# The gate rows of a matrix-memory layer made beside the projection and the scan

## The edit

- After item 21 of the projection TensorE turns the gates (two banks), after item 23 ScalarE copies them to SBUF, and after items 24 and 25 VectorE makes the cumulative sums and their difference from the input gates.
- In the ssd scan VectorE makes the running maxima and what follows from them, one piece after each of the eight units, in buffers that are no longer read.
- The prepare stage is gone. The heads' stage begins by turning these rows to columns. ScalarE copies or exponentiates the columns. The keys are turned into four PSUM banks, and VectorE scales them from the banks into SBUF, where before ScalarE copied them and VectorE scaled them in place.
- TensorE makes the scores of heads 0 and 1 before their states; the group sums of squares come between the two states. The group roots on ScalarE come ahead of the first kept outputs, and VectorE's head loop waits for them. VectorE's low part of a weight tile comes after the weights of heads 0 and 1.

The diff, cut to its core (the lines of the prepare stage that are taken out are in the functions above):

```diff
@@ -2511,6 +2515,21 @@
         tri = (mat("upto"), mat("from_"))
         tri_mask = (mat("mask_upto"), mat("mask_from"))
         mixed = u32[:, 0::2, :]
+
+        flat_pair = lambda v: v.rearrange("p (a b) -> p a b", a=2)
+        IG = BB = flat_pair(xs_tok[0:ML_HEADS, 0, 512:1024])
+        LF = MX = NM = xbc[0:ML_HEADS, 8:10, :]
+        FC = FL = flat_pair(const[0:ML_HEADS, len(CONSTS) * P:len(CONSTS) * P + 2 * S])
+        kwr = flat_pair(const[0:ML_HEADS, len(CONSTS) * P + 2 * S:CONST_W])
+        SI = Arena(GATES_AT).take(2, P)[0:ML_HEADS]
+        nm_high = sb("nm_high", [P, 2, S], F32R, at=rstd_at)
+        nm_low = sb("nm_low", [P, 2, S], F32R, at=arena_at + 4 * 8 * S)
+        ml = sb("ml", [P, 8])
+
+        def in_time(v, d, t):
+
+            part = v[:, d, t * P:(t + 1) * P]
+            return part if d == 0 else part[:, ::-1]
 
         class ScanInputs:
...
@@ -2571,7 +2590,18 @@
                                 r = 32 * (d * ST + t)
                                 mm = pe.matmul(ps[r:r + 32, 7, 0:P], dta[:, t, :], tri[d], start=True, stop=True)
                         mm.then_inc(sums_made.sem, 1)
+                    if g == 21:
+                        pe.wait_ge(gates_logged.sem, gates_logged.at(1))
+                        pe.wait_ge(rows_blocked.sem, rows_blocked.at(1))
+                        pe.wait_ge(b_copied.sem, b_copied.at(1))
+                        for bank, at in ((4, 32), (7, 48)):
+                            for d in range(2):
+                                for t in range(ST):
+                                    tr = pe.transpose(ps[0:ML_HEADS, bank, (d * ST + t) * P:(d * ST + t + 1) * P],
+                                                      gate_x[:, t, at + d * ML_HEADS:at + (d + 1) * ML_HEADS], ident)
+                            tr.then_inc(gates_turned.sem, 1)
                     if g == 24:
+                        pe.wait_ge(gates_copied.sem, gates_copied.at(2))
                         pe.wait_ge(b_copied.sem, b_copied.at(1))
@@ -2618,6 +2648,11 @@
                         act.activation(w_end[:, :, :], w_end[:, :, :], ACT.Exp).then_inc(ends_made.sem, 1)
                         act.wait_ge(rows_blocked.sem, rows_blocked.at(1))
                         act.activation(sums_high[:, :, :], sums_blocked, ACT.Copy).then_inc(rows_rounded.sem, 1)
+                    if g == 23:
+                        act.wait_ge(x_ended.sem, x_ended.at(2))
+                        for n, to, bank in ((0, IG, 4), (1, LF, 7)):
+                            act.wait_ge(gates_turned.sem, gates_turned.at(n + 1))
+                            act.activation(to.rearrange("p a b -> p (a b)"), ps[0:ML_HEADS, bank, :], ACT.Copy).then_inc(gates_copied.sem, 1)
                     if g == 25:
                         for n in range(4):
@@ -2709,6 +2744,13 @@
                         dve.wait_ge(x_made.sem, x_made.at(4))
                         dve.wait_ge(x_ended.sem, x_ended.at(2))
                         dve.tensor_copy(cbt, ps[:, 5, :]).then_inc(cb_copied.sem, 1)
+                    if g in (24, 25):
+                        d = g - 24
+                        dve.wait_ge(gates_copied.sem, gates_copied.at(2))
+                        for t in range(ST):
+                            link(dve.tensor_tensor_scan(in_time(FC, d, t), ones[0:ML_HEADS, :], in_time(LF, d, t), 0.0, ALU.mult, ALU.add))
+                    if g == 25:
+                        link(dve.tensor_tensor(BB, IG, FC, ALU.subtract))
                 return then
 
...
@@ -2813,6 +2855,41 @@
 
                 @block.vector
                 def _(dve):
+                    link = lambda ins: dve_chain.link(dve, ins)
+
+                    def first_maxima(d):
+                        t = FIRST[d]
+                        b = in_time(BB, d, t)
+                        end = t * P + (P - 1 if d == 0 else 0)
+                        link(dve.tensor_tensor_scan(in_time(MX, d, t), b, b, 0.0, ALU.max, ALU.max))
+                        link(dve.tensor_tensor(ml[0:ML_HEADS, d:d + 1], FC[:, d, end:end + 1], MX[:, d, end:end + 1], ALU.add))
+
+                    def second_maxima(d):
+                        t = FIRST[d]
+                        end = t * P + (P - 1 if d == 0 else 0)
+                        dve.tensor_scalar(kwr[:, d, :], BB[:, d, t * P:(t + 1) * P], MX[:, d, end:end + 1], None, ALU.subtract)
+                        b = in_time(BB, d, 1 - t)
+                        link(dve.tensor_tensor_scan(in_time(MX, d, 1 - t), b, b, ml[0:ML_HEADS, d:d + 1], ALU.max, ALU.max))
+
+                    def gate_rows(i):
+
+                        if i in (0, 2):
+                            first_maxima(i // 2)
+                        if i in (1, 3):
+                            second_maxima(i // 2)
+                        if i == 4:
+                            link(dve.tensor_scalar(NM, MX, -1.0, None, ALU.mult))
+                            dve.tensor_copy(nm_high[0:ML_HEADS, :, :], NM).then_inc(rows_high.sem, 1)
+                        if i == 5:
+                            for d in range(2):
+                                t = 1 - FIRST[d]
+                                dve.tensor_scalar(SI[:, d, :], NM[:, d, t * P:(t + 1) * P], ml[0:ML_HEADS, d:d + 1], None, ALU.add)
+                        if i == 6:
+                            link(dve.tensor_tensor(FL, NM, FC, ALU.subtract))
+                        if i == 7:
+                            dve.wait_ge(rows_high.sem, rows_high.at(1))
+                            dve.tensor_tensor(nm_low[0:ML_HEADS, :, :], NM, nm_high[0:ML_HEADS, :, :], ALU.subtract)
+
                     w.low(dve, 0)
                     for i in range(n + 1):
@@ -2840,6 +2917,8 @@
                                 dve.wait_ge(dve_free.sem, dve_free.at(j + 1))
                                 x = mixed[:, 2 * q:2 * q + 2, :]
                                 dve.tensor_tensor(x, x, z[:, 2 * q:2 * q + 2, :], ALU.mult).then_inc(z_gated.sem, 1)
+                        gate_rows(i)
+            rows_high.passed(1)
             z_gated.passed(KD // 2)
             pe_step.passed(n)
             act_step.passed(n)
...
+        def mlstm(w):
+
 
 
             H8 = ML_HEADS
+            SCORES, SPREAD, STATE, SPARE, OUT = (0, 1), (2, 3), 4, 5, 6
+            KEYS = (STATE, OUT, OUT + 1, SPARE)
             with stage() as block:
                 @block.tensor
                 def _(pe):
-                    for kind, at in ((0, 32), (1, 48)):
+                    def turned_rows():
+                        small = ident[0:H8, 0:H8]
                         for d in range(2):
                             for t in range(ST):
-                                tr = pe.transpose(ps[0:H8, kind, (d * ST + t) * P:(d * ST + t + 1) * P],
-                                                  gate_x[:, t, at + d * H8:at + (d + 1) * H8], ident)
-                        tr.then_inc(pe_step.sem, 1)
-                    for t in range(ST):
-                        for q in range(2):
-                            for m in range(4):
-                                tr = pe.transpose(ps[:, 2 + 2 * t + q, m * P:(m + 1) * P], mk[:, 4 * q + m, t * P:(t + 1) * P], ident)
-                            tr.then_inc(pe_step.sem, 1)
-                    for g in range(2):
-                        for k in range(4 * g, 4 * g + 4):
-                            mm = pe.matmul(ps[:, 7, g * S:(g + 1) * S], ones, gated_sq[:, k, :], start=(k % 4 == 0), stop=(k % 4 == 3))
+                                pe.transpose(ps[:, SPARE, (d * ST + t) * H8:(d * ST + t + 1) * H8], BB[:, d, t * P:(t + 1) * P], small)
+                        for d in range(2):
+                            pe.transpose(ps[:, SPARE, (4 + d) * H8:(5 + d) * H8], kwr[:, d, :], small)
+                            pe.transpose(ps[:, SPARE, (6 + d) * H8:(7 + d) * H8], SI[:, d, :], small)
+                        for t in range(ST):
+                            for d in range(2):
+                                slot = 8 + 2 * t + (d != t)
+                                tr = pe.transpose(ps[:, SPARE, slot * H8:(slot + 1) * H8], FL[:, d, t * P:(t + 1) * P], small)
+                        tr.then_inc(rows_turned.sem, 1)
+
+                    def turned_keys(n):
+                        t, q = n // 2, n % 2
+                        for m in range(4):
+                            tr = pe.transpose(ps[:, KEYS[n], m * P:(m + 1) * P], mk[:, 4 * q + m, t * P:(t + 1) * P], ident)
+                        tr.then_inc(token_keys_turned.sem, 1)
+
+                    def group_sums():
+                        for g in range(2):
+                            for k in range(4 * g, 4 * g + 4):
+                                mm = pe.matmul(ps[:, SPARE, g * S:(g + 1) * S], ones, gated_sq[:, k, :], start=(k % 4 == 0), stop=(k % 4 == 3))
                         mm.then_inc(gated_summed.sem, 1)
...
                         sel = sel_r[0:H8, hh:hh + 1].broadcast_to([H8, P])
```

(107 more changed lines are left out.)

## What the kernel has to compute

```python
def _mlstm_scan(q, k, v, ig, lf):
    ...
    fc = jnp.cumsum(lf..., axis=2)              # per chunk
    a = f_end[:, :, None] - fc + ig
    m_loc = jnp.max(a, axis=2)
    kw = k * jnp.exp(a - m_loc[:, :, None])[..., None]
    c_loc = jnp.einsum('bclhk,bclhv->cbhkv', kw, v)
    ...
    dmat = jnp.where(_lower_tri(l), fc_t[..., :, None] - fc_t[..., None, :] + ig_t[..., None, :], -jnp.inf)
    m_inter = fc_t + jnp.transpose(m_st, (1, 2, 0))[..., None]
    m_t = jnp.maximum(m_inter, jnp.max(dmat, axis=-1))
    wmat = jnp.einsum('bclhk,bcshk->bhcls', q, k) * jnp.exp(dmat - m_t[..., None])
    s_inter = jnp.exp(m_inter - m_t)
    num = wmat @ v + s_inter * (q @ c_st)
    ...
ig = gates[:, :, 0] + ig_bias
lf = jax.nn.log_sigmoid(gates[:, :, 1] + fg_bias)
hm = _bidirectional(_mlstm_scan, (q, k, v, ig[:, :, 0], lf[:, :, 0]), (q, k, v, ig[:, :, 1], lf[:, :, 1]))
y = _head_rmsnorm(y * jax.nn.silu(z), ssd_norm, SSD_GROUPS)      # the ssd mixer's output
```

## Where the time went without the edit

| before | value |
|---|---|
| time, median of 3 runs | 2787.6 us (2784.79 to 2788.59) |
| profiled execution, its own time | 2788.45 us |
| profiled execution, span | 2786.4 us |
| TensorE matmul busy | 2635.1 us (95% of the span) |
| TensorE weight load busy | 2261.7 us (81%) |
| VectorE busy | 1557.7 us (56%) |
| ScalarE busy | 1187.4 us (43%) |

### Profiler output for the unedited kernel

The page is one execution under the profiler, slowest core; times in us unless marked ns, Lnnn a source line. Parts: engine busy times, 40 slices in busy tenths (PEclk is TensorE's granted clock), DMA queues, the critical chain, the costliest instruction groups (busy, mean ns, idle before and its releaser), DMA issues. The chain is left out here.

```text
span 2786.4 us, 38989 instructions
## 1 busy us (share of the span) xinstructions
PE 2635.1 (95%) x16103; PEld 2261.7 (81%) x16103; DVE 1557.7 (56%) x2174; ACT 1187.4 (43%) x1636; POOL 112.6 (4%) x174
## 2 busy tenths in 40 slices
PE   5999999999999998999999989989977899898999
PEld 3777786876777786888887889989966899888998
DVE  4777526455777625222336564457555576565674
ACT  4222226444422225322236454444555565453664
POOL 1111300000011000000200000000000000000000
PEclk8999999999999999999999999999998999899999
DMA  8766532212566422232432235534511455331453
GB/s 287 238 222 209 156 105 63 61 61 83 179 217 214 175 106 91 76 105 90 115 106 61 87 96 181 181 137 155 180 33 54 129 181 181 123 137 62 159 174 120
DMA packets 248076, 375.50 MB, mean 135 GB/s; under 512 B 9820, under 2 KB 188568, under 8 KB 247936
## 3 DMA queue, kind: packets, MB, share of 16 engines
q1 hardware_dynamic: 228592, 300.56, 32.4%
q0 software_dynamic: 18768, 70.85, 7.9%
q10 hardware_dynamic: 576, 2.10, 0.2%
HBM read 372.34 MB, written 1.16 MB: 134 GB/s over the span
## 5 line engine op out<-in xcount | busy, mean ns | idle before, releaser
L494 PE MATMUL ps<-uh,wh 128*128 128x256 f32 (+1 forms) x4128 | 1385.1, 336 | 55.3 <-DVE ul L897 35.2
L495 PE MATMUL ps<-ul,wh 128*128 128x256 f32 (+1 forms) x4128 | 1369.0, 332 | 0.0
L496 PE MATMUL ps<-uh,wl 128*128 128x256 f32 (+1 forms) x4128 | 1368.4, 331 | 0.0
L494 PEld LDWEIGHTS ps<-uh,wh 128*128 128x128 f32 x4128 | 795.1, 193 | 169.5 <-issue 54.9
L496 PEld LDWEIGHTS ps<-uh,wl 128*128 128x128 f32 x4128 | 795.3, 193 | 71.5
L495 PEld LDWEIGHTS ps<-ul,wh 128*128 128x128 f32 x4128 | 795.9, 193 | 68.3 <-issue 0.7
L485 DVE TENSOR_TENSOR wl<-ring,wh 128x2048 fp32r<-128x2048 f32 x210 | 477.4, 2274 | 486.3 <-ACT wh L480 383.1
L480 ACT ACTIVATE wh<-ring 128x2048 fp32r<-128x2048 f32 x156 | 298.6, 1915 | 723.3 <-PE ps L496 711.2
L1229 DVE TENSOR_TENSOR wl<-ring,wh 128x2048 fp32r<-128x2048 f32 x66 | 151.3, 2293 | 300.4 <-ACT uh L1247 281.6
L763 DVE SCALAR_TENSOR_TENSOR arena<-arena,act_c 128x384 f32<-128x384 f32 x420 | 228.7, 613 | 86.8 <-DMA arena<-in_w_ada_dram 86.5
L1226 ACT ACTIVATE wh<-ring 128x2048 fp32r<-128x2048 f32 x66 | 126.4, 1915 | 335.6 <-PE ps L496 335.6
(11 more groups left out here) (365 smaller groups left out, 2210.9 us busy)
## 6 DMA issues: line engine op xcount, KB each, us to landing
ring<-in_ffn_wi_dram SPq DMA_DIRECT2D x88, 1024.0 KB, 7.5
arena<-in_w_ada_dram POOLq DMA_DIRECT2D x84, 768.0 KB, 5.1
ring<-in_ffn_w_up_dram SPq DMA_DIRECT2D x44, 1024.0 KB, 6.9
ring<-in_ffn_wo_dram SPq DMA_DIRECT2D x20, 2048.0 KB, 7.8
ring<-in_ab_w_in_dram SPq DMA_DIRECT2D x13, 2048.0 KB, 7.8
ring<-in_ffn_w_down_dram SPq DMA_DIRECT2D x10, 2048.0 KB, 7.6
ring<-in_c_w_in_dram SPq DMA_DIRECT2D x6, 2048.0 KB, 8.0
ring<-in_w_in_dram SPq DMA_DIRECT2D x20, 512.0 KB, 6.6
```

Source lines behind the costliest of these rows:

```text
L494: pe.matmul(to, sh, mh, start=start and n == 0, stop=False)
L495: pe.matmul(to, sh, ml, start=False, stop=False)
L496: mm = pe.matmul(to, sl, mh, start=False, stop=stop and last)
```

## A guess before measuring

Where the change acts, a chain of small steps across engines was taken as the bound, not TensorE. Saved 9.0 us, less 1.0 for gates' transposes and 0.5 for scan hold-ups, gives 7.5 us: 2780 us, range 2774.5 to 2785.

## Timing with the edit

Change in run time: -0.37%.

The kernel after takes 2776.6 us (median of 7 runs, 2773.09 to 2778.23) against 2786.9 us before (median of 7 runs, 2783.47 to 2788.59). The ratio is 0.9963, with a 95% interval of 0.9953 to 0.9973, so 10.2 us are gained, and between 7.5 and 13.1 us by the interval.

A forecast was written before the change was run, and what follows sets the result against it.

The forecast's parts named there:

- What is left is nearly TensorE's own work: Stretch from prepare stage's first transposes to first kept outputs: without the rows, about 14.6 us against 23.6, saving 9 us.
- three of its terms: In the stretch's sum: about 1 us back from the clock, some 2 us of later first-output work, 1.5 us roots wait.
- The clock gives back about 1 us: In the stretch before the first kept outputs: a better clock takes about 1 us off TensorE's work.
- a second term: In the stretch's sum: some 2 us of TensorE work for the first outputs that followed the 21.5 us window.
- The group roots delay the first kept outputs by 1.5 us: In the heads' stage: group roots stand ahead of the first kept outputs, for an estimated 1.5 us of wait.
- the other two terms: In the stretch's sum: about 1 us back from a better clock, and some 2 us for first outputs after the window.
- The gates' transposes cost 1.0 us in the projection: In the projection, where TensorE is full: the gates' transposes add 1.03 us.
- The rows in the scan hold it up by 0.5 us: In the scan: about 5 us of rows fit VectorE's 13.8 us free; some pieces delay products, perhaps 0.5 us in all.
- the other side of the forecast: Rows land on the scan's path, sums delay projection's end, sums and roots delay outputs: about 2791 us; slower chance 0.04.
- The keys' scaling hides: In the heads' stage: the key scaling from the banks hides behind the scores of head 1.

## Afterwards

### Why the prediction was right

The forecast was 2780 us, with a range of 2774.5 to 2785 us and 0.70 for a gain over 0.2%. Measured are 2776.6 us and a ratio of 0.9963. The time fell by 10.2 us where 7.5 us were forecast.

**Main cause.** VectorE's serial chain over the gate rows (cumulative sums, running maxima and what follows from them, on 8 partitions) stood between the scan and the first head with TensorE waiting for it, and the change moved it into time that VectorE had free. The stretch from TensorE's first work after the scan to the first kept outputs of head 0 fell from 23.6 to 13.5 us. With the rows alone put back into the stage, and everything else as after the change, the kernel took 2787.2 us against 2786.0 us of the kernel before: the whole gain was lost, and the stretch was 23.6 us again. TensorE's wait grew by 7.8 us, and its work behind the wait by 2.3 us, at a lower clock, which in that trace had fallen in the scan already, before the wait.

**What is left is nearly TensorE's own work (right).** The prediction took TensorE's busy time in the stretch and made 14.6 us of it, in place of 23.6 us; 13.5 us were measured, with TensorE busy in all of it. That the sum came so near is partly luck: three of its terms were off by 1.3 to 2.1 us, not all the same way.

**The clock gives back about 1 us (mis-sized).** This is the step that failed. The prediction took 1 us off TensorE's work for a better clock. In the kernel before, the granted clock over the stretch was 0.71, and behind the two waits a matmul of 128x512 took 0.79 us where it took 0.49 us later. With TensorE merely kept busy in these waits by 6.0 us of matmuls that nothing reads, and all of the serial rows still in place, the stretch fell from 23.6 to 19.3 us at a clock of 1.00, and the kernel took 2780.6 us against 2786.4 us. So a fallen clock cost 4.3 us in the kernel before. The change itself gave back some 2.8 us of it, not 1 us: TensorE was busy for 17.2 us in the whole stretch before, less 1.0 us for the gates' transposes, and for 13.4 us after. The forecast still came near 13.4 us because a second term was too small by about as much: behind the window that it read, which ended 4.1 us before the first kept outputs, TensorE was busy for 4.1 us more (17.2 less 13.1 us), not for 2 us, as this work ran at the low clock too. The Trainium skill says in "TensorE: Matmul & The Clock Gate", under "Part 1: The HAM clock gate", that "the default state is throttled, and activity releases the throttle"; by that rule, work in the waits should keep the clock up by itself, and these runs agree (0.71 to 1.00). Not all was given back by the change: in the kernel after the stretch stood at 0.87, and the 16 transposes of the keys took 3.45 us there for 1.91 us before.

**The group roots delay the first kept outputs by 1.5 us (mis-sized).** The group sums of squares do stand on the path with their 3.62 us, as forecast. But the roots taken of them ran on ScalarE beside the output matmuls: these ended at 2089.21 and the kept outputs began at 2089.43, where later heads show a few hundredths of a microsecond. The delay was about 0.2 us. These 1.3 us are more than the difference of 1.1 us between the 14.6 us forecast and the 13.5 us measured for the stretch; the other two terms together came out some 0.3 us too low.

**The gates' transposes cost 1.0 us in the projection (right).** The projection went from 152.8 to 153.9 us. It took 153.9 us in three traces with the transposes in it, and 152.8 us in two without.

**The rows in the scan hold it up by 0.5 us (right as a bound).** VectorE's busy time in the scan rose by 4.3 us. At a clock of 0.96 the scan took 42.2 us with the rows in it and 42.1 us without; at 0.87 and 0.88 it took 44.4 and 43.9 us. The pieces fit into VectorE's waits, and the other side of the forecast, about 2791 us by rows that land on the scan's path, did not come.

**The keys' scaling hides (right).** The last piece was ready 0.4 us before the first state started. What the merging of the two stages brings stays open. With the rows early, but a separate stage with copied keys and TensorE kept busy in its gaps, the stretch took 13.5 us at a clock of 1.00; the merged stage took 13.5 us at 0.87. With TensorE busy in all of its 3.4 us at 0.50, the merged one would take some 1.7 us less at a clock of 1.00, which is an estimate. Open too is whether the merged stage keeps the clock up. Without the extra matmuls the separate stage's stretch took 19.2 us at a clock of 0.68, in a run 4.7 us over the median; its runs spread over 16 us, those of the kernel after over 5 us. But the ratios of the two kernels to the kernel before, 0.9978 (0.9966 to 0.999) and 0.9963 (0.9953 to 0.9973), overlap. Nor was it tried how long the merged stage's stretch is at a clock of 1.00.

### What to carry to other kernels

A wait of TensorE on a serial chain is priced twice: by its length, and by what its next work takes more when the granted clock has fallen. Here the second part was 4.3 of the 23.6 us before, of which the change gave back 2.8, and the granted clock of the stretch (0.71) together with one matmul's time on either side (0.79 and 0.49 us) shows in advance that it is there. Small chains on few partitions are best cut into pieces and laid beside work in which their engine has gaps: 4.3 us of them cost 0.1 to 0.5 us in a scan whose VectorE was busy for 25 of 42 us. Where a chain can't be moved, matmuls that nothing reads are worth a try in the wait, but only as many as fit: 6.0 us of them took 4.3 us off the stretch and 5.8 us (3.3 to 8.6 us) off the kernel, and twice as many lost 2.7 us (0.3 to 5.3 us).

### What was not expected of the hardware

The granted clock varied by stretch from trace to trace in work that TensorE did alike. The scan took 40.8 us at a clock of 1.00, 42.1 us at 0.96 (three kernels, and 42.2 us in a fourth), and 43.9 and 44.4 us at 0.88 and 0.87, whether it held the gate rows or not. A single profile therefore judges a change of 2 us or less in such a stage badly, and two stretches are compared at the same clock. With the same scan instructions on all engines, the kernel after and the one with early rows and a stage of its own differed by 3.6 us there. Over 12 executions of the latter the whole time ran from 2769.0 to 2785.0 us as the mean granted clock went from 0.979 to 0.970.

One fp32 call of 128x256 left two matmul instructions in the trace (7 calls, x14) and took 0.45 us at the full clock; the length of a fill has to be reckoned by that.
